# Relative bias read from its rows, output squares summed tile by tile, last norm summed by TensorE in halves

**Profile.** The page is one execution under the profiler, slowest core; times in us unless marked ns, Lnnn a source line. Parts: engine busy times, 40 slices in busy tenths (PEclk is TensorE's granted clock), DMA queues, the critical chain, the costliest instruction groups (busy, mean ns, idle before and its releaser), DMA issues.

```text
span 494.9 us, 8546 instructions; the slowest of 8 cores (474.3 to 494.9 us)
## 1 busy us (share of the span) xinstructions
PE 438.0 (89%) x3054; PEld 396.5 (80%) x3054; DVE 278.9 (56%) x507; ACT 183.1 (37%) x290; POOL 153.9 (31%) x68
## 2 busy tenths in 40 slices
PE   0798899999999937999999999999876999999970
PEld 0787899998999837999999999999875998666650
DVE  1877621233883436678676667787469933364412
ACT  3764311153242241554555444553536200133300
POOL 0453643387250415344455554430000000000000
PEclk9999999999999986999999999999999999999985
DMA  6977133398023861355423434246998899899001
GB/s 160 301 248 245 42 104 102 103 270 228 7 80 118 154 201 46 112 189 180 159 96 130 132 132 129 93 165 224 325 337 279 310 328 250 295 315 331 23 0 27
DMA packets 29967, 86.26 MB, mean 174 GB/s; under 512 B 5352, under 2 KB 10016, under 8 KB 29920
## 3 DMA queue, kind: packets, MB, share of 16 engines
q1 hardware_dynamic: 29920, 85.66, 55.7%
HBM read 82.18 MB, written 4.64 MB: 175 GB/s over the span
## 4 chain that ended last, share of the span: by engine, by line
PE 72%; DMA 10%; DVE 9%; issue 3%; SPq 2%; ACT 2%; DVEq 0%; ACTq 0%
PE ps L699 70%; DMA prompt_w_in<-weights 7%; DMA prompt_x_tok<-x 3%; PE ps L702 2%; DVE prompt_x_tok L1393 2%; DVE prompt_sig L1510 1%; DVE prompt_w_lo L1409 1%; SPq L522 1%; DVE prompt_mh_lo L1370 1%; DVE prompt_rstd L1353 1%; DVE prompt_sig L1511 1%; DVE prompt_h L1401 0%; SPq L542 0%; ACT prompt_w_hi L1143 0%; SPq L531 0%
## 5 line engine op out<-in xcount | busy, mean ns | idle before, releaser
L680 POOL TENSOR_TENSOR prompt_w_lo<-prompt_w_in,prompt_w_hi 128x1024 fp32r<-128x1024 f32 x64 | 153.7, 2424 | 179.2 <-ACT prompt_w_hi L1143 100.1
L699 PE MATMUL ps<-prompt_h,prompt_w_hi 128*128 128x384 f32 (+1 forms) x448 | 136.1, 377 | 0.0
L1143 ACT ACTIVATE prompt_w_hi<-prompt_w_in 128x1024 fp32r<-128x1024 f32 x88 | 91.3, 1053 | 90.2 <-DMA prompt_w_in<-weights 90.1
L699 PE MATMUL ps<-prompt_h,prompt_w_lo 128*128 128x192 f32 (+1 forms) x352 | 102.2, 290 | 0.0
L699 PEld LDWEIGHTS ps<-prompt_h,prompt_w_hi 128*128 128x128 f32 x448 | 84.2, 190 | 7.5
L699 PE MATMUL ps<-prompt_w_hi,prompt_h 128*128 128x256 f32 x384 | 70.2, 284 | 4.1 <-DVE prompt_mem_v L1438 3.5
L699 PEld LDWEIGHTS ps<-prompt_h,prompt_w_lo 128*128 128x128 f32 x352 | 67.7, 192 | 4.2
L699 PEld LDWEIGHTS ps<-prompt_w_hi,prompt_h 128*128 128x128 f32 x384 | 60.2, 192 | 5.0 <-issue 5.0
L699 PE MATMUL ps<-prompt_w_lo,prompt_h 128*128 128x256 f32 x192 | 54.3, 283 | 0.0
L699 PE MATMUL ps<-prompt_u,prompt_w_hi 128*128 128x384 f32 x128 | 37.1, 361 | 5.1 <-DVE prompt_w_lo L1409 5.1
L1409 DVE TENSOR_TENSOR prompt_w_lo<-prompt_w_in,prompt_w_hi 128x1024 fp32r<-128x1024 f32 x24 | 30.2, 1274 | 13.1 <-ACT prompt_w_hi L1143 12.6
(11 more groups left out here) (177 smaller groups left out, 689.5 us busy)
## 6 DMA issues: line engine op xcount, KB each, us to landing
prompt_w_in<-weights SPq DMA_DIRECT2D x88, 512.0 KB, 5.6
prompt_w<-weights SPq DMA_DIRECT2D x26, 1024.0 KB, 11.3
prompt_mem_tok<-mem SPq DMA_DIRECT2D x4, 512.0 KB, 6.0
prompt_x_tok<-x SPq DMA_DIRECT2D x4, 512.0 KB, 12.8
bias_full<-bias_rows SPq DMA_DIRECT2D x1, 1152.0 KB
prompt_bias<-bias_full SPq DMA_DIRECT2D x2, 576.0 KB, 12.9
out_mk<-prompt_mem_kT SPq DMA_DIRECT2D x2, 512.0 KB, 10.1
out_mv<-prompt_mem_v SPq DMA_DIRECT2D x2, 512.0 KB, 11.5
```

The lines of the kernel that those rows point to most:

```text
L680: G.tensor_tensor(w_lo[:, s, :, :], w_in[:, s, :, :], w_hi[:, s, :, :].bitcast(F32), ALU.subtract).then_inc(S("w_lo_done"), 1)
L699: return nc.tensor.matmul(out, lhs, rhs, start=start, stop=True, skip_group_check=True)
L1143: A(w_hi[:, w % RING, :, :], w_in[:, w % RING, :, :], ACT.Copy).then_inc(S("w_hi_done"), 1)
```

**Old kernel.**

| what | value |
|---|---|
| time, median of 3 runs | 496.34 us (495.86 to 498.38) |
| the profiled execution's own time | 496.46 us |
| its span on core 5, the slowest | 494.9 us |
| spans of cores 0 to 4 | 491.5, 489.6, 491.3, 485.6, 492.3 us |
| spans of cores 6 and 7 | 481.7, 474.3 us |
| mean granted TensorE clock of the cores | 0.962 to 0.974 of full speed |
| TensorE matmul busy | 438.0 us, 89% of the span |
| VectorE, ScalarE, GpSimd busy | 56%, 37%, 31% of the span |
| weight tiles of the ring | 88 loads of 512 KB, median 5.6 us from issue to landing |
| full bias table, DRAM to DRAM | 1 transfer of 1152 KB, issued at 156.22 us |
| its loads into SBUF | 2 of 576 KB, median 12.9 us to landing, issued at 401.5 to 402.2 us |
| issue time of these two on SyncE's queue | 644 to 770 ns each |
| end of the last out-projection matmuls | about 479.4 us |

**Computes.**

```python
for i in range(DEPTH):                       # DEPTH = 2
    h = rmsnorm(x, pre_norm[i])
    mk, mv = project_mem(mem, mem_norm[i], w_mem_kv[i])
    ...                                      # i = 0: stick-breaking attention, 12 heads
    # i = 1: window attention, 24 heads in 3 groups, 64 queries, 192 keys
    s = einsum(q, k) * SWA_HD ** -0.5 + bias     # bias[h, q, key] depends on key - q alone
    ...
    u = concat([o, om]) * silu(z)
    x = x + rmsnorm(u @ w_out[i], post_norm[i])
```

**Patch.**

- The DRAM-to-DRAM transfer and its full table are gone. The bias is read from the 24 rows in DRAM straight into SBUF, at the place where the table was loaded, by 12 transfers of 96 KB, one for each pair of heads.
- The first layer's output squares are added one tile at a time by VectorE (7 adds of 128x192) between its other work on the output tiles; the reduction is gone. The squares of the new residual are taken in two halves by ScalarE and added as a tree (4, 2, 1 tiles) by VectorE. The order of four weight splits and of the memory keys' evacuations around them is moved.
- At the end, the first half of the output is turned in the middle of the last group of matmuls. ScalarE squares each half straight from PSUM; VectorE multiplies by the gains while it copies each half out; TensorE sums the squares of all 8 tiles itself with 8 matmuls against ones; then VectorE multiplies by the norm's factor in two wide operations in place of 8 narrow ones and adds the residual.

```diff
-                sp.wait_ge(S("bias_out"), 16)
-                sp.dma_start(a["bias_full"], bass.AP(a["bias_rows"].tensor, CHUNK - 1,
-                                                     [[REL, SWH], [-1, CHUNK], [1, KEYS]])).then_inc(S("bias_full"), 16)
...
-                sp.wait_ge(S("bias_full"), 16)
-                for half in range(2):
-                    src = a["bias_full"].rearrange("(t two) q k -> two q t k", two=2)[half]
-                    sp.dma_start(bias[half * CHUNK:(half + 1) * CHUNK, 0, :, :], src).then_inc(S("bias_in"), 16)
+                sp.wait_ge(S("bias_out"), 16)
+                for t in range(SWT):
+                    src = bass.AP(a["bias_rows"].tensor, 2 * t * REL + CHUNK - 1, [[REL, 2], [-1, CHUNK], [1, KEYS]])
+                    sp.dma_start(bias[:, 0, t, :], src).then_inc(S("bias_in"), 16)
...
-            i = multiply_group(out, p, gated, c * KT, not c)
+            if (half, c) == (1, 1):
+
+                multiply_group(out, p, gated, KT, False, range(0, KT // 2))
+                moved(pe, ("out1", 0))
+                turn_tiles(("y1t", 0), y_tok[:, 0, :])
+                i = multiply_group(out, p, gated, KT, False, range(KT // 2, KT))
+            else:
+                i = multiply_group(out, p, gated, c * KT, not c)
...
+        def sum_outputs(half):
+
+            pe.wait_ge(S("sq_done"), 5 + KT + 2 + half + 1)
+            for k in range(half * KT // 2, (half + 1) * KT // 2):
+                i = mm(ps[:, NORM_BANK, 0:NO], ones, y1_sq[:, k, :], k == 0)
+            return i
+
+        sum_outputs(0)
         moved(pe, ("out1", 1))
         turn_tiles(("y1t", 1), y_tok[:, 1, :])
-        for half in range(2):
-
-            pe.wait_ge(S("sq_summed"), 4 + half + 1)
-            i = mm(ps[:, NORM_BANK, 0:NO], ones, rs[:, half * NO:(half + 1) * NO], half == 0)
-        i.then_inc(S("sum_done"), 1)
+        sum_outputs(1).then_inc(S("sum_done"), 1)
...
         for half in range(2):
-            ks = slice(half * KT // 2, (half + 1) * KT // 2)
-            moved(act, ("y1t", half))
-            squares(y1_sq[:, ks, :], y1[:, ks, :])
+            projected(act, ("y1t", half))
+            squares(by_tile(y1_sq, half * GT), turned_tiles(("y1t", half)))
         rstd(4, NO)
...
+        def sum_output(m):
+
+            dve.wait_ge(S("sq_done"), 5 + m + 1)
+            i = V.tensor_tensor(rs[:, 0:NQ], y_sq[:, 0, :] if m == 1 else rs[:, 0:NQ], y_sq[:, m, :], ALU.add)
+            if m < KT - 1:
+                chain(i)
+            else:
+                i.then_inc(S("sq_summed"), 1)
...
+            if m > 1:
+                sum_output(m - 1)
+        sum_output(KT - 1)
...
-        sum_squares(2, y_sq, NQ)
-        for w in range(RING_TILES - 4, RING_TILES - 2):
-            split_lo(w)
...
+        split_lo(RING_TILES - 4)
...
-            name = ("y1t", half)
-            projected(dve, name)
-            ks = slice(half * KT // 2, (half + 1) * KT // 2)
-            done(V.tensor_copy(by_tile(y1, half * GT), turned_tiles(name)), name)
-            dve.wait_ge(S("sq_done"), 8 + half)
-            V.tensor_reduce(rs[:, half * NO:(half + 1) * NO], y1_sq[:, ks, :].rearrange("p k n -> p n k"), AX.X, ALU.add).then_inc(
-                S("sq_summed"), 1)
-        add_residual(4, y1, 1, x_res[:, :, NQ - NO:NQ], NO)
+            dve.wait_ge(S("sq_done"), 5 + KT + 2 + half + 1)
+            for k in range(GT):
+                i = V.tensor_scalar(y1[:, half * GT + k, :], turned_tile(("y1t", half), k),
+                                    gains[:, 1, 1, half * GT + k:half * GT + k + 1], None, ALU.mult)
+            i.then_inc(S("y_gained"), 1)
+        dve.wait_ge(S("rstd_done"), 5)
+        for half, ks in enumerate(halves):
+            dve.wait_ge(S("y_gained"), half + 1)
+            V.tensor_tensor(y1[:, ks, :], y1[:, ks, :], rs[:, 0:NO].unsqueeze(1).broadcast_to([P, KT // 2, NO]), ALU.mult).then_inc(
+                S("norm_used"), 1)
+        for half, ks in enumerate(halves):
+            dve.wait_ge(S("norm_used"), 2 + half + 1)
+            res = x_res[:, ks, NQ - NO:NQ]
+            V.tensor_tensor(res, res, y1[:, ks, :], ALU.add).then_inc(S("x_new"), 1)
```

More of the change, by code:

```diff
@@ L260, in build_program @@
         a[n] = nc.dram_tensor(n, s, F32, kind="ExternalOutput").ap()
-    a["bias_full"] = nc.dram_tensor("bias_full", [SWH, CHUNK, KEYS], F32, kind="Internal").ap()
     a["bias_rows"] = nc.dram_tensor("bias_rows", [SWH, REL], F32, kind="Internal").ap()
@@ L303 @@
     + [f"w_in{i}" for i in range(2 * RING)] + [f"w1_in{i}" for i in range(17)]
-    + ["consts_r", "bias_ready", "bias_sb", "bias_out", "bias_full", "bias_masked", "pads_set", "w_hi_done",
+    + ["consts_r", "bias_ready", "bias_sb", "bias_out", "bias_masked", "pads_set", "w_hi_done",
        "w_lo_done", "w_lo_done_v", "half_used", "half1_used"]
@@ L307 @@
     + ["sq_done", "sq_summed", "sum_done", "ln_done", "rstd_done", "norm_used", "x_gained", "tok_scaled", "tok_hi", "tok_lo",
-       "h1_ready", "x_new"]
+       "h1_ready", "x_new", "y_gained"]
     + ["s_ready", "p_ready", "p_turned", "pt_sb", "att_o", "exp_done", "neg_max", "sink_arg", "sink_exp"]
@@ L483, in pair_step_done, with by_tile, turned_tiles, turned_tile @@
         eng.wait_ge(sems[f"pair_{what}{side}"], n + 1)
+    def by_tile(dst, n0):
+        tiles = dst[:, n0:n0 + GT, :]
+        return tiles if NO == P else tiles.rearrange("p (b t) n -> p t b n", b=2)
+    def turned_tiles(name):
+        out = ps[:, bank(name), 0:GT * NO]
+        return out.rearrange("p (t n) -> p t n", t=GT) if NO == P else out.rearrange("p (t b n) -> p t b n", t=2, b=2)
+    def turned_tile(name, i):
+        at = (i if NO == P else (i % 2) * 2 + i // 2) * NO
+        return ps[:, bank(name), at:at + NO]
     def last_use(w):
@@ L608, in sync @@
                 sp.dma_start(a["bias_rows"], bias_rows[0:SWH, :]).then_inc(S("bias_out"), 16)
-            if w == T_HEAD + sh.ring + 1:
-                sp.wait_ge(S("bias_out"), 16)
-                sp.dma_start(a["bias_full"], bass.AP(a["bias_rows"].tensor, CHUNK - 1,
-                                                     [[REL, SWH], [-1, CHUNK], [1, KEYS]])).then_inc(S("bias_full"), 16)
             if w == T_QM + RING and not sh.past:
@@ L1004, in tensor, with multiply_group @@
             finish(i, ("k1", n))
-        def multiply_group(out, p, src, k0, start):
+        def multiply_group(out, p, src, k0, start, ks=range(KT)):
             first, second = raw(RING_TILES + RING1_UNIT * p), raw(RING_TILES + RING1_UNIT * (p + 1))
@@ L1014, in multiply_group @@
             left, right = (o.rearrange("p (c n) -> p c n", c=2) for o in (left, right))
-            for k in range(KT):
+            for k in ks:
                 mm(left, src(k0 + k), first[:, :, k, :], start and k == 0)
@@ L1120, in tensor @@
                 p += 2
-                if n == (1, 1):
-                    moved(pe, ("out1", 0))
-                    turn_tiles(("y1t", 0), y_tok[:, 0, :])
             elif x in ("s", "t", "v"):
                 window_step(x, n)
+        def sum_outputs(half):
[4 more added lines that the diff above has]
+        sum_outputs(0)
         moved(pe, ("out1", 1))
         turn_tiles(("y1t", 1), y_tok[:, 1, :])
-        for half in range(2):
-            pe.wait_ge(S("sq_summed"), 4 + half + 1)
-            i = mm(ps[:, NORM_BANK, 0:NO], ones, rs[:, half * NO:(half + 1) * NO], half == 0)
-        i.then_inc(S("sum_done"), 1)
+        sum_outputs(1).then_inc(S("sum_done"), 1)
     def scalar(act):
@@ L1267, in scalar @@
             moved(act, ("out", m))
-            i = A(y_sq[:, m, :], yT[:, m, :], ACT.Square)
-            if m == KT - 1:
-                i.then_inc(S("sq_done"), 1)
+            squares(y_sq[:, m, :], yT[:, m, :])
             if m == 2:
@@ L1276, in scalar @@
                     split_hi(w)
+        rstd(2, NQ)
         split_hi(RING_TILES - 3)
-        rstd(2, NQ)
         split_hi(RING_TILES - 2)
+        for half in range(2):
+            ks = slice(half * KT // 2, (half + 1) * KT // 2)
+            act.wait_ge(S("x_new"), half + 1)
+            squares(y_sq[:, ks, :], x_res[:, ks, :])
         split_hi(RING_TILES - 1)
-        act.wait_ge(S("x_new"), 2)
-        squares(y_sq[:, :, :], x_res[:, :, :])
         rstd(3, NQ)
@@ L1348, in chain, with sum_tokens @@
             dve.wait_ge(S("dve_step"), step[0])
-        def sum_squares(n, src, cols):
-            dve.wait_ge(S("sq_done"), 4 + n)
-            V.tensor_reduce(rs[:, 0:cols], src[:, :, 0:cols].rearrange("p k n -> p n k"), AX.X, ALU.add).then_inc(S("sq_summed"), 1)
+        def sum_output(m):
[5 more added lines that the diff above has]
+                i.then_inc(S("sq_summed"), 1)
+        def sum_tokens():
+            dve.wait_ge(S("sq_done"), 5 + KT + 2)
+            chain(V.tensor_tensor(y_sq[:, 0:4, :], y_sq[:, 0:4, :], y_sq[:, 4:8, :], ALU.add))
+            chain(V.tensor_tensor(y_sq[:, 0:2, :], y_sq[:, 0:2, :], y_sq[:, 2:4, :], ALU.add))
```

(26 more changed lines are left out.)

**Forecast.** TensorE was taken to bound the kernel, so only its gaps and the tail could give time: 9.5 + 1.4 + 3.3 - 1.2 = 13.0 us less, 483.3 us, 8 times in 10 from 478.5 to 489.5 us.

**Effect.** New time over old: 1.0109, so slower.

The changed kernel took 503.78 us (median of 12 runs) against 497.41 us of the kernel before (12 runs beside it). The ratio is 1.0109, 95% interval 1.0081 to 1.0137: about 1% slower, where 13 us less were forecast. Three of the changed kernel's 12 runs (517.2 to 545.9 us) fell in a slower state, with some cores at a lower granted clock, and are left out of the ratio. The profiled execution took 502.62 us, with a span of 501.0 us on core 4; the spans of cores 0 to 6 are 490.0 to 501.0 us, their clocks 0.965 to 0.972.

A forecast was written before the change was run, and what follows sets the result against it.

The forecast's parts named there:

- the price of the loads: Bias loads: 12 issues in place of two, perhaps 6 us more on SyncE's queue, charged as 1.2 us lost.
- Its rival for "slower": Bias load: reading the small rows is slow, bias 20 us late, another late load keeps TensorE's gap; about 503 us; slower 0.03.
- the early gap: TensorE's 11.1 us wait for attention, after a ring load delayed behind the table's expansion; 9.5 us gained by removing the expansion.
- The values' store: Same queues as the late ring load: the store stays, so only 9.5 of the 11.1 us wait were counted.
- The two norms: First layer's norm: adds replace the 2.77 us reduction, 1.4 us gained; second norm's sum: nothing; tail: 3.3 us.
- the shorter tail: Behind the last matmuls: earlier copy, no 0.60 us reduction, wide multiplies, fewer copies before the square; 3.3 us gained together.

**Why the prediction was wrong.**

The main cause: the 12 loads of the bias each had 2 heads as the leading dimension of their source, and moved over about 2 of the core's 16 DMA engines, at 43 to 45 GB/s and 13.9% of the engines' time. The bias landed 41 us after its first issue and TensorE stood 23.5 us for it. With the rows read by two loads that have 64 queries in front (the same bytes in the same pieces, though the shift of the bias comes out turned round), and everything else of the change kept, the kernel took 479.5 us in place of 503.78 us, and no wait for the bias was left in TensorE's list.

- **Step that failed: the price of the loads.** The prediction charged 12 issues in place of two with 6 us of SyncE's queue and 1.2 us of the end, about what ten more issues like the two old ones (644 and 770 ns) would take. It had no term for how fast the loads would move in their new shape. In fact each load held the queue 2.18 us (median), and 96 KB in 2.18 us is 45 GB/s: the queue ran at the pace of the transfers. A charge of 1.2 us became a wait of 23.5 us and about 5 us at half clock after it (430.7 to 436 us); between the kernels with the bad and the good loads lie 24.3 us.
- **The shape, shown both ways.** Loading a full table by 12 transfers with 2 heads in front gave the same 2182 ns each, a 17.0 us wait of TensorE, and 509.8 us in one run, against 493.43 us with the table's two loads. Loading the rows by 24 transfers with 64 queries in front gave 582 ns each and 484.73 us. So it is neither the small region nor, in the main, the number of transfers. The trace's records of the single pieces say the same: from 400 to 413 us of the changed kernel two pieces, at times three, were in flight at nearly every moment; in the two loads with 64 in front it was 15 to 18 for most of the time (396 to 400 us). The Trainium skill, "DMA: Bandwidth & Descriptors", section "Why a DMA increments its semaphore by 16 and not by 1", says that a transfer uses the largest number of engines up to 16 that divides the slowest dimension other than 1 of both its access patterns. By that rule a source of 2 x 64 x 192 into 128 partitions gets 2 engines; the trace agrees, with 13.9% of 16 engines, 2.2, and so do the two loads with 64 in front, at 178 GB/s and a full DMA share. Which engines carried the data, the runs do not show, and no leading dimension between 2 and 64 was run.
- **Its rival for "slower" had the chain but not the cause.** Given 3 chances in 100 with all other ways to be slower, it had the bias land 20 us late and stall VectorE, which happened; but it blamed the re-reading of the small rows and kept the early gap. With the rows re-read by two loads with 64 queries in front, the loads landed in 11.0 to 14.7 us, as the table's had; and the early gap was gone. That its 503 us met the time is luck.
- **The early gap: right, undersized.** The 1152 KB expansion made a ring load take 18.71 us and TensorE wait 11.1 us; without it TensorE was busy 39.30 of the 40 us from 150 to 190 us, against 28.64 before. The prediction counted 9.5 us. Between the kernel with the table and its two loads (493.43 us) and the one that reads the rows in two loads (479.5 us) lie 13.9 us by the medians, with a spread of 6 us over 10 runs and of 4 us over 4. The gap also brought the clock down, which the prediction left out: it stood at 0.50 from 182 to 194 us before, so that TensorE's first 5 us of work behind the gap ran at half speed. An estimate from these rows is 11.1 us and half of 5 us, 13.6 us. The values' store lands in 4.6 us after, 16.2 before; the sum kept it as a remaining hindrance, and it was none.
- **The two norms: right.** For adds in place of a reduction at the first layer's norm 1.4 us were forecast; TensorE's wait there fell from 4.2 to 2.8 us on the slowest core of each kernel. For the shorter tail 3.3 us were forecast, though the parts given (1.5, 0.2, 0.8 and 0.5 us) add up to 3.0. From the last out-projection matmul to the first store it fell from 8.39 to 5.06 us, of which 0.4 us went to the turn that now stands among those matmuls. With the table and its two loads put back and both norms' parts kept, the kernel took 493.43 us against 496.94 us, ratio 0.9934 (0.9897 to 0.997): about 3.5 us for the 4.7 forecast.

So the gains came: from 496.94 us before to 479.5 us with good loads it is 17.4 us, where 14.2 were counted before the charge for the loads, and that time lies inside the stated range. The loads' shape took 24.3 us back, from 479.5 to 503.78 us.

**What to carry to other kernels.**

When a transfer is rewritten, look at its leading dimension beside its bytes and pieces: a short one can leave most DMA engines idle, and in a queue that works in order everything behind it waits too. A flat low rate with a low DMA share, and issue times in step with that rate, are how it shows; what helped here was a long dimension (the 64 queries) in front, and two large transfers did somewhat better than 24 small ones (479.5 and 484.73 us, with overlapping runs). Both kernels that read the rows so turned the bias's shift round. A kernel that keeps the shift right and has 64 in front, for instance from rows stored in reverse order, was not run.

**What the runs showed of the hardware that had not been expected.**

- About 2 engines' worth of transfers held a steady 43 to 45 GB/s, about 22 GB/s an engine. With a full DMA share on the same 768-byte pieces the rate was 178 GB/s, about 11 an engine: some eight times the engines gave four times the rate. By the trace's records the usual piece was no slower (median 36 ns, against 39 ns on two engines); about a tenth of the pieces took over 100 ns and made up nearly half of the busy time. Why these were slow, the runs do not show.
- Issues on SyncE's queue are not of fixed cost: 2182 ns (median) for a 96 KB load with 2 in front, 582 ns for a 48 KB load with 64 in front, 627 to 1037 ns for a 576 KB one.
- A wait read from a trace is not its whole price. Behind the early wait of 11.1 us the clock was at half for TensorE's first 5 us of work, which by estimate makes 13.6 us; 13.9 us were measured, by medians whose runs spread too far to tell the two prices apart.
